# A down projection by pairs of token tiles: seven block products, with block sums on GpSimd and the vector engine

**Trace summary.** One profiled execution on the slowest core, in us unless ns is written; L12 is line 12 of the kernel. 1 busy time (PEld: TensorE's weight loads), 2 busy tenths in 40 slices (PEclk: granted clock), 3 DMA queues, 4 the chain that ended last, 5 costly groups with the idle time before them and its releaser, 6 DMA issues.

```text
span 1903.2 us, 24366 instructions
## 1 busy us (share of the span) xinstructions
PE 1850.8 (97%) x10222; PEld 968.1 (51%) x10222; DVE 737.5 (39%) x1720; ACT 435.9 (23%) x931; POOL 94.2 (5%) x119
## 2 busy tenths in 40 slices
PE   7999999999999999999999999999999999999997
PEld 5444488888744446544646333333645646333332
DVE  5757365456500224015636100004697645100005
ACT  4223023322200003114601111112247601111112
POOL 0001000000000000000000200001011000200001
PEclk9999999999999999999998999999999998999999
DMA  4204422222251122200144899997112144899994
GB/s 175 67 26 150 190 88 88 81 73 74 83 206 59 66 103 89 89 1 1 67 155 167 311 426 417 420 404 279 45 45 100 45 155 166 315 426 419 412 407 177
DMA packets 75423, 336.30 MB, mean 177 GB/s; under 512 B 6776, under 2 KB 18056, under 8 KB 62896
## 3 DMA queue, kind: packets, MB, share of 16 engines
q1 hardware_dynamic: 61056, 285.16, 38.9%
q0 software_dynamic: 11232, 38.30, 5.5%
q10 hardware_dynamic: 3024, 11.25, 1.5%
HBM read 311.07 MB, written 23.09 MB: 176 GB/s over the span
## 4 chain that ended last, share of the span: by engine, by line
PE 92%; DVE 4%; ACT 2%; issue 1%; DMA 1%; ACTq 0%; DVEq 0%
PE psum L1356 26%; PE psum L700 22%; PE psum L994 14%; PE psum L1086 8%; PE psum L939 4%; PE psum L1224 3%; PE psum L1265 2%; PE psum L1240 2%; PE psum L1167 2%; PE psum L1203 1%; PE psum L1338 1%; PE psum L1451 1%; PE psum L712 1%; PE psum L1382 1%; PE psum L1511 1%
## 5 line engine op out<-in xcount | busy, mean ns | idle before, releaser
L1356 PE MATMUL psum<-ring,scratch 128*32 128x512 f32 x3840 | 503.8, 593 | 3.0 <-DVE scratch L2660 1.6
L1356 PEld LDWEIGHTS psum<-ring,scratch 128*32 128x32 f32 x3840 | 140.5, 110 | 280.8 <-issue 272.7
L700 PE MATMUL psum<-ring,xT 128*128 128x512 f32 (+2 forms) x448 | 168.2, 533 | 0.6 <-PE psum L700 0.3
L700 PE MATMUL psum<-xT,ring 128*128 128x256 f32 (+1 forms) x496 | 160.9, 483 | 3.4 <-ACT xT L1629 1.8
L994 PE MATMUL psum<-xT,ring 128*128 128x256 f32 x704 | 156.7, 380 | 3.3 <-PE psum L994 3.0
L1086 PE MATMUL psum<-ring,scratch 128*128 128x512 f32 x352 | 152.8, 593 | 1.9 <-PE psum L1086 1.5
L994 PEld LDWEIGHTS psum<-xT,ring 128*128 128x128 f32 x704 | 132.7, 190 | 25.4 <-issue 7.9
L2658 DVE TENSOR_TENSOR scratch<-psum,scratch 128x512 f32<-128x512 f32 x24 | 16.6, 691 | 304.5 <-PE psum L1356 304.5
L700 PEld LDWEIGHTS psum<-xT,ring 128*128 128x128 f32 x496 | 93.3, 190 | 68.1 <-issue 61.0
L1356 PE MATMUL psum<-xT,scratch 128*32 128x512 f32 x768 | 127.0, 593 | 0.0
L700 PEld LDWEIGHTS psum<-ring,xT 128*128 128x128 f32 x448 | 79.7, 190 | 85.7 <-issue 77.5
(11 more groups left out here) (408 smaller groups left out, 1995.5 us busy)
## 6 DMA issues: line engine op xcount, KB each, us to landing
ring<-in_moe_w_gate SPq DMA_DIRECT2D x28, 2048.0 KB, 11.3
ring<-in_moe_w_up SPq DMA_DIRECT2D x28, 2048.0 KB, 14.0
ring<-in_moe_w_down SPq DMA_DIRECT2D x24, 2048.0 KB, 12.7
ring<-in_w_up SPq DMA_DIRECT2D x11, 2048.0 KB, 8.0
xT<-in_moe_w_down SPq DMA_DIRECT2D x8, 2048.0 KB, 11.4
expert_rows<-scratch ACTq DMA_DIRECT2D x20, 512.0 KB, 10.7
ring<-in_w_down SPq DMA_DIRECT2D x4, 2048.0 KB, 10.4
ring<-in_even_w_in SPq DMA_DIRECT2D x4, 2048.0 KB, 9.0
```

The lines of the kernel that those rows point to most:

```text
L700: mm = nc.tensor.matmul(out_, lhsT, rhs, start=(j == 0), stop=(j == len(pairs) - 1))
L1356: mm = nc.tensor.matmul(bank[r, :], lhsT[:, t, r], w_[:, t, c0:c0 + 512], start=(t == 0), stop=(t == nk - 1))
```

**Starting point.**

| what | value |
|---|---|
| median of 3 executions | 1904.9 us (1904.88 to 1908.49) |
| the profiled execution, own time | 1904.95 us |
| its span in the trace | 1903.2 us |
| TensorE matmul (PE), busy | 1850.8 us, 97% |
| vector engine (DVE), busy | 737.5 us, 39% |
| ScalarE (ACT), busy | 435.9 us, 23% |
| GpSimd (POOL), busy | 94.2 us, 5% |
| DMA | 336.30 MB, mean 177 GB/s |
| chain that ended last, share of PE | 92% |

**Computes.**

```python
        hf = rms_norm(x, norm2_g[l]) @ w_up[l]
        hf = causal_dwconv(hf, ffn_conv_w[l], ffn_conv_b[l])
        gt, val = jnp.split(hf, 2, axis=-1)
        x = x + (jax.nn.gelu(gt) * val) @ w_down[l]
        gate = jax.nn.sigmoid(rms_norm(x, norm3_g[l]) @ w_pg[l])
        x = x + (p[l] @ w_pe[l]) * gate
```

**Modification.** The hidden activations A and the weights B of the stage `down` are cut into blocks: for two token tiles (a pair, `q`), a11 and a21 are the two tiles at a step k of the first 11 feature tiles, a12 and a22 the same at step k + 11; b11, b12 (first 11 steps, two column halves) and b21, b22 are the weights. Instead of eight block products, four output blocks are formed from seven: products 1 to 7, each into a bank of its own, of blocks and of sums of blocks. A chunk now holds two steps from each half of the features with all 1024 columns; six chunks make a pair, the last of them with one step, so the twelve chunks read `w_down` twice. GpSimd makes four sums of weight blocks for each chunk (one written over b12), the vector engine four sums of activation blocks. At the end of a pair ScalarE copies three banks out and the vector engine adds seven results into the four output blocks. Tiles 0 and 1 are normalized and transposed by halves while the second pair runs.

```diff
-    for half in (0, 1):
-        plan += [("w_down", k, min(8, FT - k), half * 512, 512) for k in range(0, FT, 8)]
+    for q in range(2):
+        plan += [("w_down", k, min(2, FT // 2 - k), 0, 1024) for k in range(0, FT // 2, 2)]
...
+DOWN_ORDER = (1, 2, 6, 7, 5, 3, 4)
+DOWN_CHUNKS = -(-FT // 4)
+DOWN_BANK = [{p: i for i, p in enumerate(DOWN_ORDER)}, {p: (i + 7) % 8 for i, p in enumerate(DOWN_ORDER)}]
+DOWN_PRODUCTS = len(DOWN_ORDER) * 2 * DOWN_CHUNKS
...
+            if c[0] == "w_down":
+                return (1, 2, 0, 4)[(at - DOWN_FIRST) % 4]
...
+        down_sums = [tuple(part_of_slot(s, 1024 * i, 2, 512) for i in range(3)) + (part_of_slot(s, 3072, 4, 2, P),) for s in (3, 5)]
+        half_a, half_u, half_e, half_g = (overlay[:, 16 + 512 * i:16 + 512 * (i + 1)] for i in range(4))
+        def down_steps(d):
+            return by_name["w_down"][d][1][1:3]
+        def down_weights(d):
+            at, (_, _, nk, _, _) = by_name["w_down"][d]
+            v = ring[:, slot_of[at], 0:2 * nk * D].rearrange("p (g k h n) -> p g k h n", g=2, k=nk, h=2)
+            return v[:, 0, :, 0], v[:, 0, :, 1], v[:, 1, :, 0], v[:, 1, :, 1]
+        def down_hidden(d):
+            k0, nk = down_steps(d)
+            n = 2 * (d // DOWN_CHUNKS)
+            return [hidden[:, k:k + nk, (n + t) * P:(n + t + 1) * P] for t in range(2) for k in (k0, FT // 2 + k0)]
...
-            return 2 * i % 8
+            return (6, 0, 2, 4, 0, 2, 4, 6)[i]
...
+            def turn_half(n, j):
+                pe.wait_ge(tile_ready, norm_base["down"] + n + 1)
+                pe.wait_ge(tile_taken, norm_base["down"] + 2 * n + j)
+                for t in range(4):
+                    mm = nc.tensor.transpose(banks[6][:, t * P:(t + 1) * P],
+                                             tile_normed[:, n % 2, (4 * j + t) * P:(4 * j + t + 1) * P], ident)
+                mm.then_inc(tile_turned, 1)
...
-                for j, (at, c) in enumerate(by_name["w_down"]):
-                    arrived(at)
-                    w_ = slot_view(at, c)
-                    half_, k0 = j // 3, c[1]
-                    pe.wait_ge(val_scaled, k0 + c[2])
-                    for n in range(NT):
-                        if j == 0:
-                            pe.wait_ge(up_copied, UP_COPIED["C12", UP_CHUNKS - 1])
-                            pe.wait_ge(up_added, UP_ADDED["C11", UP_CHUNKS - 1])
-                        for t in range(c[2]):
-                            mm = nc.tensor.matmul(banks[4 * half_ + n][:, :], hidden[:, k0 + t, n * P:(n + 1) * P],
-                                                  w_[:, t, :], start=(k0 + t == 0), stop=(k0 + t == FT - 1))
+                for d in range(2 * DOWN_CHUNKS):
+                    q, first, last = d // DOWN_CHUNKS, d % DOWN_CHUNKS == 0, d % DOWN_CHUNKS == DOWN_CHUNKS - 1
+                    k0, nk = down_steps(d)
+                    b11, b12, b21, b22 = down_weights(d)
+                    a11, a12, _, a22 = down_hidden(d)
+                    t1, t2, t4, s = down_sums[d % 2]
+                    def make(p, lhs, rhs):
+                        for t in range(nk):
+                            mm = nc.tensor.matmul(banks[DOWN_BANK[q][p]], lhs[:, t, :], rhs[:, t, :],
+                                                  start=(first and t == 0), stop=(last and t == nk - 1))
                         mm.then_inc(out_mm, 1)
-                        if j == 5:
-                            if n == NT - 1:
-                                release(out_mm, OUT_MM["down"] + NT * 6)
-                            turn_behind("down", n)
-                    if j < 5:
-                        release(out_mm, OUT_MM["down"] + NT * (j + 1))
+                    arrived(by_name["w_down"][d][0])
+                    pe.wait_ge(val_scaled, FT // 2 + k0 + nk)
+                    if d == 0:
+                        pe.wait_ge(up_copied, UP_COPIED["C12", UP_CHUNKS - 1])
+                        pe.wait_ge(up_added, UP_ADDED["C11", UP_CHUNKS - 1])
+                    if q == 1 and d % DOWN_CHUNKS in (1, 2):
+                        pe.wait_ge(out_used, DOWN_TAKEN[0, 4])
+                        turn_half(d % DOWN_CHUNKS - 1, 0)
+                    make(1, a11, b11)
+                    if first and q == 1:
+                        pe.wait_ge(down_copied, DOWN_COPIES[0, 1])
+                    make(2, a12, b21)
+                    pe.wait_ge(weight_sums, down_summed(d, 2))
+                    pe.wait_ge(down_token_sums, down_tokens_summed(d))
+                    if first and q == 1:
+                        pe.wait_ge(out_used, DOWN_TAKEN[0, 2])
+                    make(6, s[:, 1], t2)
+                    if q == 1 and d % DOWN_CHUNKS in (1, 2):
+                        turn_half(d % DOWN_CHUNKS - 1, 1)
+                    pe.wait_ge(weight_sums, down_summed(d, 3))
+                    if first and q == 1:
+                        pe.wait_ge(out_used, DOWN_TAKEN[0, 6])
+                    make(7, s[:, 2], b12)
+                    if first and q == 1:
+                        pe.wait_ge(down_copied, DOWN_COPIES[0, 7])
+                    make(5, s[:, 0], t1)
+                    if first and q == 1:
+                        pe.wait_ge(down_copied, DOWN_COPIES[0, 5])
+                    make(3, s[:, 3], b22)
+                    pe.wait_ge(weight_sums, down_summed(d, 4))
+                    if first and q == 1:
+                        pe.wait_ge(out_used, DOWN_TAKEN[0, 3])
+                    make(4, a22, t4)
+                    release(out_mm, down_made(d, 4))
...
+            def down():
+                for q in range(2):
+                    for p, to in ((1, half_a), (7, half_g), (5, half_e)):
+                        act.wait_ge(out_mm, down_made(DOWN_CHUNKS * (q + 1) - 1, p))
+                        A(to, banks[DOWN_BANK[q][p]], ACT.Copy).then_inc(down_copied, 1)
+                    root_tile("down", 2 * q)
+                    root_tile("down", 2 * q + 1)
...
+                    if c == UP_CHUNKS - 1:
+                        sums_of_hidden(0)
+                        sums_of_hidden(1)
                     for k in range(4 * c, 4 * c + 4):
                         finish_convolution(k)
                     if c + 2 < UP_CHUNKS:
                         c11(c + 2)
+            def sums_of_hidden(d):
+                k0, nk = down_steps(d)
+                a11, a12, a21, a22 = down_hidden(d)
+                s = down_sums[d % 2][3][:, :, 0:nk]
+                dve.wait_ge(val_scaled, FT // 2 + k0 + nk)
+                if d >= 2:
+                    dve.wait_ge(out_mm, down_made(d - 2, 4))
+                else:
+                    dve.wait_ge(F["up"].mm, UP_MADE[4, UP_CHUNKS - 1])
+                done = down_tokens_summed(d) - 4
+                V.tensor_tensor(s[:, 0], a21, a22, ALU.add).then_inc(down_token_sums, 1)
+                V.tensor_tensor(s[:, 2], a11, a21, ALU.subtract).then_inc(down_token_sums, 1)
+                dve.wait_ge(down_token_sums, done + 1)
+                V.tensor_tensor(s[:, 1], s[:, 0], a11, ALU.subtract).then_inc(down_token_sums, 1)
+                dve.wait_ge(down_token_sums, done + 3)
+                V.tensor_tensor(s[:, 3], a12, s[:, 1], ALU.subtract).then_inc(down_token_sums, 1)
+            def down():
+                def add_bank(q, p, to, other):
+                    dve.wait_ge(out_mm, down_made(DOWN_CHUNKS * (q + 1) - 1, p))
+                    V.tensor_tensor(to, banks[DOWN_BANK[q][p]], other, ALU.add).then_inc(out_used, 1)
+                def first_tile(q):
+                    x11, x12 = x[:, 2 * q, 0:512], x[:, 2 * q, 512:1024]
+                    add_bank(q, 2, x11, x11)
+                    dve.wait_ge(down_copied, DOWN_COPIES[q, 1])
+                    add_bank(q, 6, half_u, half_a)
+                    dve.wait_ge(out_used, DOWN_TAKEN[q, 6])
+                    step(V.tensor_tensor(x11, x11, half_a, ALU.add))
+                    dve.wait_ge(down_copied, DOWN_COPIES[q, 5])
+                    step(V.tensor_tensor(half_a, half_u, half_e, ALU.add))
+                    add_bank(q, 3, x12, x12)
+                    dve.wait_ge(out_used, DOWN_TAKEN[q, 3])
+                    step(V.tensor_tensor(x12, x12, half_a, ALU.add))
+                def second_tile(q):
+                    x21, x22 = x[:, 2 * q + 1, 0:512], x[:, 2 * q + 1, 512:1024]
+                    step(V.tensor_tensor(half_g, half_g, half_u, ALU.add))
+                    step(V.tensor_tensor(x21, x21, half_g, ALU.add))
+                    step(V.tensor_tensor(half_g, half_g, half_e, ALU.add))
+                    step(V.tensor_tensor(x22, x22, half_g, ALU.add))
+                    add_bank(q, 4, x21, x21)
+                    dve.wait_ge(out_used, DOWN_TAKEN[q, 4])
+                def take_half(n, j):
+                    dve.wait_ge(tile_turned, norm_base["down"] + 2 * n + j + 1)
+                    gain = FEATURE_GAIN["down"][:, 4 * j:4 * j + 4].unsqueeze(2).to_broadcast([P, 4, P])
```

(43 more changed lines are left out.)

**Outcome.** The kernel now needs 1.3% more time.

The changed kernel takes 1928.88 us (median of 4 executions, 1928.3 to 1930.05) against 1904.89 us before: 1.0127 times as long, with a 95% interval of 1.0114 to 1.014. The change was forecast to save 18 us and costs 24.

What follows compares the result with a forecast made beforehand. TensorE was taken to bound the kernel: 1904.9 us, less 19.3 for 22 matmuls, plus 1 for first waits, gave about 1886.6 us, between 1884.5 and 1893.

Steps and rivals of the forecast that it cites:

- Fewer matmuls: Stage `down` on TensorE: 22 of 176 matmuls go, at 0.875 us each, saving 19.3 us; nothing gained is a matmul.
- GpSimd keeps ahead of TensorE: Each full chunk: four GpSimd sums of about 2.5 us, 10 us in all, fit within TensorE's 12.3 us.
- reading the weights twice: Stage `down`: 23 MB in some 135 us, about 170 GB/s, below the mean of the whole span.
- The vector engine's prices: Stage `down`: four sums of 256 columns at an estimated 0.43 us each, under 2 us a chunk; adds at 0.69 us.
- eleven adds of 0.69 us: End of a pair, vector engine: these and the norms lie behind the next pair or the gate products of tiles 0 and 1.
- One us for first waits: Start of stage `down` and change of pair: 1 us allowed in all for first waits.
- The rival that was named: GpSimd's sums stretch to 4 us beside the vector engine, 16 us a chunk, time about 1927 us; slower given 0.05.

**Why the prediction was wrong.**

**The main cause.** GpSimd's sums block the vector engine's sums, and the vector engine then holds up TensorE at two places. With GpSimd's sums cut to 16 of the 512 columns of each step, which leaves out nearly all of their work, and nothing else moved, the kernel took 1892.6 us in place of 1928.9: 36.3 us. In the two traces the stage of the down projection, from its first matmul to the first of the gate, shrank from 178.7 to 142.1 us, which adds up: the wait for the first activation sums fell from 15.2 to 1.2 us (14.0), the wait for the first normalized tile from 17.4 to 0.4 us (17.0), and the work behind the two waits, which had run at a lower granted clock (0.76 and 0.58 of full in those stretches), gave back 5.6 us. Behind the stage the two traces take the same, 1232.8 and 1232.9 us.

**Fewer matmuls: right in the main.** The prediction took 22 of 176 matmuls away, at 0.875 us each, or 19.3 us. A chunk of 14 matmuls without a stall shows 12.27 us, 0.876 each.

**GpSimd keeps ahead of TensorE: right.** Its sums of 1024 columns were put at 2.5 us and took 2.53 to 2.61. TensorE's loads waited 1.0 us for them in all. Nor did reading the weights twice hold TensorE up: none of its waits in the stage ends with a DMA.

**The vector engine's prices: the step that failed.** They were taken from rows in which GpSimd was idle, 0.69 us for 512 columns and from it an estimated 0.43 for 256, and nothing was allowed for GpSimd running beside them. Beside GpSimd, groups of the same forms show means of up to 1.71 us for either, and single ones up to 2.7 us, the length of one GpSimd sum. At the end of the first pair the prediction had eleven adds of 0.69 us and the norms hidden behind the next pair's products. Seven of the eleven have both operands in SBUF, and five of these came out at 2.71 to 2.73 us in the timeline or the chain, so the first tile was ready 17.4 us after TensorE wanted it. The Trainium skill, in "SBUF — State Buffer", section "Who interferes with whom", says that a vector instruction with two SBUF inputs contends with a GpSimd instruction that reads SBUF, and that the second to issue blocks for the whole of the first. The trace agrees: of two sums of 512 columns beside GpSimd, the one with both operands in SBUF took 2.72 us and the one with an operand in PSUM 0.69.

**One us for first waits: too small.** The sum allowed 1 us for first waits at the start of the stage and at the change of pair. At the start of the stage the first activation sums stand in the vector engine's queue behind four convolutions of the chunk before, twelve instructions. At their own speed these leave TensorE 1.2 us of wait, as the run with GpSimd's sums cut to 16 columns shows. With two chunks' weight sums running on GpSimd at that moment the wait was 15.2 us. Cutting only those two chunks' sums took exactly this wait back to 1.2 us and left the other at 17.4.

**The rival that was named had the wrong engine.** It feared that GpSimd's sums would stretch to 4 us beside the vector engine and gave 1927 us. That the time came out near it is chance: GpSimd's sums hardly stretched (2.6 us at most in a group's mean), and the vector engine's did. With GpSimd's sums by pieces of 256 columns, and so with more GpSimd time in all (143.1 us against 114.0), the kernel took 1902.3 us.

**What was lost besides.** Even without the blocking, with GpSimd's sums cut to 16 columns, the stage gained 14.0 us (156.18 to 142.14), not 19.3. TensorE's waits from the start of the stage to the start of `gate` come to 5.6 us there (nine chunk ends of 0.3, the 1.2, and four of 0.4), against 2.3 us before. Of the other 2 us, 0.4 is the price of a matmul: within a chunk they follow one another at 0.859 us (eight from 533.44 to 540.31 us in that run), as 0.875 already holds the old stage's chunk ends, so 22 are worth 18.9 us. Another 0.4 is the transposes, 2.1 us by halves against 1.7. The rest is not told apart. The prediction had allowed 1 us where 5 were lost.

**What to carry to other kernels.**

Before work goes to an idle GpSimd, list what the vector engine does at the same moments: each of its instructions with two SBUF operands may wait for a whole GpSimd instruction, 2.7 us here for a sum that costs 0.7. It matters only where the vector engine stands on the path, as at the hand-over between stages, and a busy share of 39% over the whole kernel does not tell that. Shorter GpSimd instructions take most of the wait back (1928.9 to 1902.3 us), although they cost GpSimd more time. That is still hardly better than the kernel before (0.9985 times its time).

**What the runs showed of the hardware that was not expected.**

Neither engine starves. Where both had work queued, vector sums with two SBUF operands and GpSimd's sums alternated one for one, and GpSimd gave up little: for the same instruction 2.79 us beside the vector engine's sums of 512 columns (from 611.78 us), and 2.34 where the vector engine was idle (from 653.56 us).

A stall costs more than its length. Windows of the changed kernel (PE, PEld, DVE, ACT, POOL busy, then granted clock, DMA share, GB/s) in and behind each wait:

```profile
520.00:534.00 14.00, 0.00 (x0) 0.00 (x0) 13.79 (x13) 1.08 (x2) 8.71 (x4) 0.59 0.15 61
534.00:546.00 12.00, 11.42 (x20) 4.66 (x20) 10.17 (x18) 1.84 (x3) 0.00 (x0) 0.76 0.06 6
...
620.00:632.00 12.00, 0.00 (x0) 0.00 (x0) 11.42 (x14) 0.20 (x1) 7.96 (x4) 0.50 0.17 70
632.00:640.00 8.00, 7.40 (x14) 3.61 (x15) 3.75 (x9) 0.20 (x1) 0.00 (x0) 0.58 0.01 2
```

While TensorE idled the clock fell to its lower level (0.50 of full, 1.2 GHz). The ten matmuls behind the first wait took 11.44 us, and 8.84 where it was 1.2 us long. The first chunk behind the second wait, with its transposes, took 16.1 us (632.60 to 648.70) against 13.1. That is 2.6 and 3.0 us on top of the waits. The second figure varies: with only the first two chunks' sums cut, the same wait of 17.4 us was followed by a first chunk of 14.7 us, 1.6 us more than 13.1.

The profiled runs begin the stage at 512.62 us before, at 515.52 us after, and at 515.93, 514.42 and 512.85 us in the experiments, with the same computation ahead of it. Between 140 and 160 us they show a granted clock of 1.00, 0.83, 0.83, 0.91 and 1.00 in this order, so the later starts go with a lower clock there. Why it falls in some runs stays open. It is why the stage is compared from its own start.
